# A causal mask added in PSUM by an identity product, in place of two VectorE mask operations (stick-breaking branch)

**Profiler page.** The page is one execution under the profiler, slowest core; times in us unless marked ns, Lnnn a source line. Parts: engine busy times, 40 slices in busy tenths (PEclk is TensorE's granted clock), DMA queues, the critical chain, the costliest instruction groups (busy, mean ns, idle before and its releaser), DMA issues.

```text
span 1413.8 us, 18510 instructions
## 1 busy us (share of the span) xinstructions
PE 1349.3 (95%) x7297; PEld 1129.9 (80%) x7297; DVE 1007.9 (71%) x1475; ACT 699.8 (50%) x997; POOL 1.2 (0%) x9
## 2 busy tenths in 40 slices
PE   2799999999999999999989999999999999999997
PEld 1688887999877887888868888789987778788886
DVE  5788877487887757787756887756889767567553
ACT  2543335555667447334365333464456654644343
POOL 0000000000000000000000000000000000000000
PEclk9799999999999999999999999999999999999999
DMA  9999885654343544998828998738334455297550
GB/s 336 321 348 326 301 287 188 179 155 150 134 160 134 199 149 156 336 312 302 292 90 286 306 305 298 263 96 239 127 136 170 135 169 189 81 322 252 179 178 30
DMA packets 211078, 304.48 MB, mean 215 GB/s; under 512 B 12039, under 2 KB 145935, under 8 KB 210992
## 3 DMA queue, kind: packets, MB, share of 16 engines
q1 hardware_dynamic: 208024, 300.68, 63.3%
q10 hardware_dynamic: 2968, 2.62, 0.6%
HBM read 302.19 MB, written 1.07 MB: 215 GB/s over the span
## 4 chain that ended last, share of the span: by engine, by line
PE 83%; DVE 7%; ACT 4%; issue 3%; DMA 2%; SPq 1%; ACTq 0%; DVEq 0%
PE ps L1382 24%; PE ps L1384 24%; PE ps L1383 24%; ACT w_hi L606 2%; PE ps L1578 2%; DMA arena<-in_ada_w 1%; PE ps L1479 1%; DVE w_lo L897 1%; PE ps L1395 1%; PE ps L1550 1%; PE ps L1791 1%; PE ps L1599 1%; DVE arena L940 1%; DVE x L985 1%; DVE arena L970 1%
## 5 line engine op out<-in xcount | busy, mean ns | idle before, releaser
L897 DVE TENSOR_TENSOR w_lo<-w_raw,w_hi 128x2048 fp32r<-128x2048 f32 x204 | 466.2, 2288 | 145.2 <-ACT w_hi L606 144.5
L606 ACT ACTIVATE w_hi<-w_raw 128x2048 fp32r<-128x2048 f32 x204 | 389.8, 1911 | 184.2 <-PE ps L1384 144.7
L1382 PE MATMUL ps<-w_hi,h_hi 128*128 128x512 f32 (+2 forms) x1056 | 410.9, 389 | 12.2 <-DVE h_lo L948 12.2
L1384 PE MATMUL ps<-w_hi,h_lo 128*128 128x512 f32 (+2 forms) x1056 | 401.0, 380 | 0.0
L1383 PE MATMUL ps<-w_lo,h_hi 128*128 128x512 f32 (+2 forms) x1056 | 400.9, 380 | 0.0
L1382 PEld LDWEIGHTS ps<-w_hi,h_hi 128*128 128x128 f32 x1056 | 200.8, 190 | 52.7 <-issue 14.9
L1384 PEld LDWEIGHTS ps<-w_hi,h_lo 128*128 128x128 f32 x1056 | 200.8, 190 | 38.1
L1383 PEld LDWEIGHTS ps<-w_lo,h_hi 128*128 128x128 f32 x1056 | 201.2, 191 | 36.9 <-issue 1.9
L1382 PE MATMUL ps<-w_hi,act_hi 128*128 128x512 f32 x480 | 189.7, 395 | 7.9 <-DVE act_lo L1031 7.9
L1384 PE MATMUL ps<-w_hi,act_lo 128*128 128x512 f32 x480 | 188.1, 392 | 0.0
L1383 PE MATMUL ps<-w_lo,act_hi 128*128 128x512 f32 x480 | 188.0, 392 | 0.0
(11 more groups left out here) (205 smaller groups left out, 1277.1 us busy)
## 6 DMA issues: line engine op xcount, KB each, us to landing
arena<-in_ada_w SPq DMA_DIRECT2D x52, 1024.0 KB, 7.6
w_raw<-in_w_in SPq DMA_DIRECT2D x104, 512.0 KB, 4.4
w_raw<-in_ffn_w_gate SPq DMA_DIRECT2D x88, 512.0 KB, 3.9
w_raw<-in_ffn_w_up SPq DMA_DIRECT2D x88, 512.0 KB, 4.9
w_raw<-in_ffn_w_down SPq DMA_DIRECT2D x88, 512.0 KB, 4.4
arena<-in_ada_w SPq DMA_DIRECT2D x40, 512.0 KB, 6.4
w_raw<-in_w_branch SPq DMA_DIRECT2D x24, 512.0 KB, 4.8
w_raw<-in_w_out SPq DMA_DIRECT2D x16, 512.0 KB, 4.0
```

The lines of the kernel that those rows point to most:

```text
L606: act.activation(w_hi[:, u % RING, :], w_raw[:, u % RAW, :], ACT.Copy).then_inc(hi_ready, 1)
L897: dve.tensor_tensor(w_lo[:, u % RING, :], w_raw[:, u % RAW, :], w_hi[:, u % RING, :].bitcast(F32), ALU.subtract).then_inc(lo_ready, 1)
L1382: pe.matmul(out_, lh, rh, start=first, stop=False, skip_group_check=True)
L1384: return pe.matmul(out_, ll, rh, start=False, stop=last, skip_group_check=True)
```

**Timings so far.**

- time, median of 3 runs (lowest, highest): 1416.21 us (1415.47, 1416.4)
- profiled execution: time, span: 1415.57 us, 1413.8 us
- TensorE matmul busy: 1349.3 us, 95%
- VectorE busy: 1007.9 us, 71%
- ScalarE busy: 699.8 us, 50%
- granted TensorE clock, mean: 0.984
- DMA, first of 40 slices; mean over the span: 336 GB/s; 215 GB/s

**Task.**

```python
z = jnp.einsum('bhqd,bhkd->bhqk', qh[:, :, s0:s1], kh[:, :, :s1]).astype(jnp.float32) * scale
strict = jnp.arange(s1)[None, :] < jnp.arange(s0, s1)[:, None]
log_keep = jnp.where(strict, jax.nn.log_sigmoid(-z), 0.0)
later = lax.cumsum(log_keep, axis=3, reverse=True) - log_keep
w = jnp.where(strict, jnp.exp(jax.nn.log_sigmoid(z) + later), 0.0)
outs.append(jnp.einsum('bhqk,bhkd->bhqd', w.astype(vh.dtype), vh[:, :, :s1]))
```

**Modification.** VectorE no longer adds -1e30 to its copy of z and no longer multiplies softplus(z) with a 0/1 mask. Instead TensorE adds 0 or -1e30 to the two diagonal blocks of z in PSUM, as the last product of each score group: identity times a 128x128 strict mask, both in fp32r, read twice by a broadcast, 256 columns written. softplus of -1e30 is 0 and the later exponential is 0, so both masks are had from this one. The two 128x384 constants become one of 128x128; VectorE makes fp32r copies of it and of the identity once, ahead of the first mixing.

```diff
--- before.py
+++ after.py
@@ -141,8 +141,9 @@
         ident = sb("ident", [P, P])
         neg_tri = sb("neg_tri", [P, P])
         neg_ones = sb("neg_ones", [P, P])
-        causal01 = sb("causal01", [P, 3 * P])
-        causal_neg = sb("causal_neg", [P, 3 * P])
+        strict_neg = sb("strict_neg", [P, P])
+        strict_r = sb("strict_r", [P, P], F32R)
+        ident_r = sb("ident_r", [P, P], F32R)
         cmp_neg = sb("cmp_neg", [P, TOK, NCMP])
         cmp_01 = sb("cmp_01", [P, TOK, NCMP])
         ln_t = sb("ln_t", [P, 2, DEPTH * NSUB * KC])
@@ -308,6 +309,7 @@
         p_ready = sem("p_ready")
         mid_done = sem("mid_done")
         mask_done = sem("mask_done")
+        strict_ready = sem("strict_ready")
         pt_ready = sem("pt_ready")
         pv_done = sem("pv_done")
         y_hi = sem("y_hi")
@@ -796,7 +798,7 @@
             for i in range(2):
                 act.dma_start(bias[:, HEADS * i:HEADS * i + HEADS, :],
                               bass.AP(tensor=sc.tensor, offset=i * 8 * 384, ap=[[1, P], [384, 8], [1, 256]])).then_inc(setup_in[2], 16)
-            for dst, src in ((neg_tri, "k_negtri"), (causal01, "k_causal01"), (causal_neg, "k_causalneg")):
+            for dst, src in ((neg_tri, "k_negtri"), (strict_neg, "k_strictneg")):
                 act.dma_start(dst[:, :], A[src]).then_inc(const_in, 16)
             act.dma_start(cmp_neg[:, :, :], A["k_cmpneg"]).then_inc(const_in, 16)
             act.dma_start(cmp_01[:, :, :], A["k_cmp01"]).then_inc(const_in, 16)
@@ -812,7 +814,7 @@
                 ffn(l, 0)
                 boundary(l, 0, FFN_UNITS)
                 act.preload_act_table_set(EXP_TANH)
-                act.wait_ge(const_in, 6 * 16)
+                act.wait_ge(const_in, 5 * 16)
                 for p in range(MIX_UNITS):
                     v = kind_at(p)
                     if p < QKV_UNITS:
@@ -1120,10 +1122,8 @@
                     if n >= 26:
                         dve.wait_ge(mid_done, l * NJ + n - 1)
                     dve.scalar_tensor_tensor(out=job_p[:, b, :], in0=ps[:, SB + b, 0:3 * P], scalar=0.0,
-                                             in1=job_s[:, b, :], op0=ALU.max, op1=ALU.add)
-                    dve.tensor_tensor(job_z[b], ps[:, SB + b, 0:3 * P], causal_neg[:, :], ALU.add).then_inc(s_read, 1)
-                    dve.wait_ge(s_read, l * NJ + n + 1)
-                    dve.tensor_tensor(job_p[:, b, :], job_p[:, b, :], causal01[:, :], ALU.mult).then_inc(p_ready, 1)
+                                             in1=job_s[:, b, :], op0=ALU.max, op1=ALU.add).then_inc(p_ready, 1)
+                    dve.tensor_copy(job_z[b], ps[:, SB + b, 0:3 * P]).then_inc(s_read, 1)
                     return
                 if kind == "a":
                     own.done(dve.tensor_tensor(st[:, 4:6], st[:, 4:6], st[:, 6:8], ALU.add))
@@ -1139,6 +1139,7 @@
 
                 dve.wait_ge(mid_done, l * NJ + n + 1)
                 dve.wait_ge(pv_done, l * NJ + n - 1)
+                dve.wait_ge(s_read, l * NJ + n + 1)
                 dve.tensor_tensor(job_t[:, n % 2, :], ps[:, sums_bank(n), 0:3 * P], job_z[n % 2], ALU.add).then_inc(mask_done, 1)
 
             def pair_out(l, n):
@@ -1220,8 +1221,11 @@
             for l in range(DEPTH):
                 ffn(l, 0)
                 boundary(l, 0, FFN_UNITS)
-                dve.wait_ge(const_in, 6 * 16)
+                dve.wait_ge(const_in, 5 * 16)
                 dve.wait_ge(setup_in[2], 32)
+                if l == 0:
+                    dve.tensor_copy(strict_r[:, :], strict_neg[:, :])
+                    dve.tensor_copy(ident_r[:, :], ident[:, :]).then_inc(strict_ready, 1)
                 for p in range(MIX_UNITS):
                     v = kind_at(p)
                     if p == 0:
@@ -1537,11 +1541,16 @@
                     for e in range(2):
                         hs = slice(DH * e, DH * e + DH)
                         q, k = cq[hs, h // 2, :], ck[hs, h // 2, :]
-                        pe.matmul(ps[:, SB + e, 0:S], k[:, 0:P], q, start=True, stop=True)
+                        pe.matmul(ps[:, SB + e, 0:S], k[:, 0:P], q, start=True, stop=False, skip_group_check=True)
                     for e in range(2):
                         hs = slice(DH * e, DH * e + DH)
                         q, k = cq[hs, h // 2, :], ck[hs, h // 2, :]
-                        pe.matmul(ps[:, SB + e, S:S + P], k[:, P:2 * P], q[:, P:2 * P], start=True, stop=True).then_inc(sc_done, 1)
+                        pe.matmul(ps[:, SB + e, S:S + P], k[:, P:2 * P], q[:, P:2 * P], start=False, stop=False, skip_group_check=True)
+                    pe.wait_ge(strict_ready, 1)
+                    for e in range(2):
+                        z = ps[:, SB + e, 0:S + P].rearrange("p (a b) -> p a b", b=P)
+                        pe.matmul(z[:, 0:3:2, :], ident_r[:, :], strict_r[:, :].unsqueeze(1).to_broadcast([P, 2, P]),
+                                  start=False, stop=True, skip_group_check=True).then_inc(sc_done, 1)
                     return
                 for e in range(2):
                     hs = slice(DH * e, DH * e + DH)
@@ -1663,7 +1672,7 @@
                 ffn(l, 0)
                 h_columns(l, 1, 0)
                 sum_cols(ada_acc, 2 * KC, KC, mods_before(l, 1), last=False)
-                pe.wait_ge(const_in, 6 * 16)
+                pe.wait_ge(const_in, 5 * 16)
 
                 def value_unit(p, t, between=None):
 
@@ -1861,10 +1870,7 @@
     out = {"k_ident": np.eye(P)}
 
     out["k_negtri"] = -(p[:, None] >= p[None, :]).astype(np.float32)
-    before = (p[:, None] < p[None, :]).astype(np.float32)
-    one = np.ones((P, P), np.float32)
-    out["k_causal01"] = np.concatenate([before, one, before], 1)
-    out["k_causalneg"] = np.where(out["k_causal01"] > 0, 0.0, NEG)
+    out["k_strictneg"] = np.where(p[:, None] < p[None, :], 0.0, NEG)
     t = p[:, None, None] + P * np.arange(TOK)[None, :, None]
     ok = np.arange(NCMP)[None, None, :] * CMP_STRIDE + CMP_BLOCK - 1 <= t
     out["k_cmp01"] = ok.astype(np.float32)
```

**After the run.** Change in run time: -0.35%.

| | before | after |
|---|---|---|
| median of six runs each, side by side | 1416.12 us | 1410.74 us |
| lowest to highest | 1415.47 to 1417.77 us | 1409.65 to 1414.01 us |
| profiled execution: time, span | 1415.57 us, 1413.8 us | 1414.01 us, 1412.2 us |

The ratio is 0.9965, 95% interval 0.9953 to 0.9977: faster by 0.35%, where no measurable change was forecast, and 1410.74 us lies under the range of 1413.7 to 1418.4 us. The profiled execution of after is its slowest of the six.

A forecast was written before the change was run, and what follows sets the result against it. TensorE, busy for 95% of the span, was taken to bound the stretches where the change acts. Products 3.0 plus copies 0.1, minus waits 3.0 and constants 0.2, gave -0.1 us: 1416.1 us, range 1413.7 to 1418.4.

The forecast's parts named there:

- Where the change acts: Third-branch running sums at each layer's last pair: mask work counts only in four TensorE waits, 4.0 us in all.
- Added on TensorE, all of it on the path: Two fp32r products of 256 columns for each of eight pairs, all lengthening the path: 3.0 us.
- At the other six pairs nothing is won: Third-branch pairs other than each layer's last: TensorE does not wait there, so removing mask work gains nothing.
- the forecast's 1.5: Last pair of each layer: second running sum about 1.5 us earlier, twice, 3.0 us of the 4.0.
- The price of the product: Mask products on TensorE: 0.12 us each, 0.31 us first after an fp32 group; 0.37 us a pair, 3.0 us for eight.
- The larger price named for the other side: Mask products: fp32r/fp32 switch costs at both edges, weights reload unhidden, 0.7 us a pair, 1419.1 us; chance of slower 0.07.
- VectorE's two copies: Two 128x128 copies on VectorE, made once, outside any wait seen: 0.1 us allowed.
- The constants: Loads at the kernel's opening: 320 KB less, up to 1.0 us of DMA time, counted as 0.2 us gained.

The follow-up runs named there:

- the second trace of after: The changed kernel run again with no edit, timed against the kernel before: 1411.11 us, ratio 0.9978 (0.9969 to 0.9988).

**Why the prediction was wrong.**

**The main cause of the gain.** VectorE's third operation per job, the multiplication with the 0/1 mask, kept TensorE waiting at the last pair of heads of each layer; without it the waits, 4.0 us in the rows of TensorE, are gone. With an operation of the same length put back in its place, and the mask product kept, the kernel took 1414.68 us, ratio to before 1.0001 (0.9991 to 1.0011), against 1411.11 us and 0.9978 (0.9969 to 0.9988) for the changed kernel on the same chip. The third-branch stage of a layer went from 45.53 us to 44.19 us with the change and to 45.92 us with the operation put back.

**Where the change acts: right.** The prediction said that TensorE bounds the stage and that VectorE's mask work counts only where TensorE waits for it, at the last pair of each layer. The only waits that went are those four.

**"Added on TensorE, all of it on the path": wrong; this is the step that failed.** The forecast removed 1.5 us of waiting a layer at the last pair, which leaves about 0.5 of the 1.98 us, and then charged the time of all products in full, 3.0 us. But the products stand on TensorE ahead of that wait: they make TensorE come 0.99 us later to the last pair, and this delay first fills what is left of the wait. With an operation of the same length put back in VectorE's work, so that TensorE waits as before, the products lengthened a layer's stage by only 0.39 us (45.92 us against 45.53), and the first wait shrank from 1.60 to 1.01 us. The wait that the forecast's gain leaves was measured without the products: with VectorE's third operation removed at the last pair only, the stage took 43.87 us, with it removed everywhere 43.22 us, so 0.65 us a layer was left, 1.3 us in all. The forecast counted both this wait and the products that fill it.

**"At the other six pairs nothing is won", and VectorE's start held fixed: wrong without the products, nearly right with them.** The prediction took the first VectorE operation at the last pair to start where it did (457.02 us in the trace) and moved only what follows. But VectorE comes to the last pair out of a row of work without a pause: from the masks of the pair before it goes straight into the gated sums of the second branch and the weight split. The start of this work, the weight split's start and the distance between them, in the trace of before and of after:

```
before   441.50   447.19   5.69 us
after    442.42   446.92   4.50 us
```

So it is done 1.19 us earlier relative to its begin. In the kernel before, ScalarE waits for VectorE right behind this row of work, and VectorE then for ScalarE's half of the weight split, before it comes to the last pair (the timeline of before, idle time and releaser in brackets):

```profile
451.51 0.53 ACT L731 ACTIVATE arena<-arena 128x384 f32<-128x384 f32 x1 [3.25 <-DVE arena L1142]
...
454.81 2.29 DVE L897 TENSOR_TENSOR w_lo<-w_raw,w_hi 128x2048 fp32r<-128x2048 f32 x1 [2.87 <-ACT w_hi L606]
```

The whole chain moves up, and the last pair's first operation starts 40.66 us into the stage instead of 41.48. TensorE meanwhile arrives 0.99 us later, because of its own products, and no wait is left. Without the products the last pair is worth 1.66 us a layer, near the forecast's 1.5, and the three pairs before it the 0.65 us above, where the forecast had nothing. With the products either of the two, VectorE's earlier start or TensorE's later arrival, is enough for that wait. By an estimate from the traces TensorE would wait 0.02 us if VectorE kept its third operation at the three pairs before: the running sum would be free 42.47 us into the stage, and TensorE reaches it at 42.45 us. No run has this combination.

**The price of the product: the right kind of cost, too large; 3.0 us forecast, 1.9 us measured.** The prediction charged 0.12 us for a product of 256 columns and up to 0.31 us for the first after an fp32 group, 0.37 us a pair. The 0.31 us was misread: in the chain of waits it reaches from 290.07 us to the product's modelled end, and the timeline of before has the next product's start 0.22 us after its own, 0.10 us more than in a row of its kind:

```profile
290.00 0.38 PE L1382 MATMUL ps<-h_hi,w_hi 128*128 128x256 f32 x1
290.22 0.28 PE L1383 MATMUL ps<-h_lo,w_hi 128*128 128x256 f32 x1
290.34 0.28 PE L1384 MATMUL ps<-h_hi,w_lo 128*128 128x256 f32 x1
```

Leaving the product out of the changed kernel, where no wait is left, shortened a layer's stage of four pairs by 0.97 us, 0.24 us a pair: as much as two products at 0.12 us and nothing for the change of kind. The 0.1 us that the first product takes longer behind the score products (64 rows) was paid before as well, by the transposes or running sum behind them: the transposes took 0.31 us to the next start, and 0.24 us after. A switch that only moves from one instruction to the next is no cost. The larger price named for the other side does not come out of its own sum either: 0.7 us a pair gives 1418.7 us, not 1419.1.

**Sum of the stage.** Forecast 3.0 - 3.0 = 0; measured 2.7 us, the same in three traces that keep the changed kernel's third-branch code. Counted without the products the gain is 4.6 us and the products then cost 1.9; counted with the waits still there the products cost 0.8 us and the removal then gives 3.5. Of the 2.7 us, 1.0 is the products' lower price, 1.3 the wait that they fill, and 0.3 that the last pair gave 3.3 us and not 3.0.

**VectorE's two copies: 0.1 us allowed, nothing seen.** They take 0.22 us each at 264.2 and 264.4 us, and between 240 and 285 us the matched matmuls of before and after drift by 0.01 us.

**The constants: the forecast's 0.2 us can't be seen.** Both old constants loaded beside the new one: 1410.68 us, ratio 0.9976 (0.9967 to 0.9986), as without them. The kernel before with the small constant alone: ratio 1.0008 (0.9997 to 1.0018).

**The range was too narrow for what the clock does.** The first comparison gave 5.4 us, the longer one on another chip 3.1 us by its ratio (1.7 to 4.4 us). The stage gives 2.7 us. That alone, 1413.4 us from 1416.12, would have been just under the range, and the rest of the 5.4 us widened the miss. For the rest no work of the change was found: outside the stage the matched matmuls of before and after drift against each other by 1.5 to 1.6 us wherever one of the traces has a stretch of 3.4 us at a granted clock of 0.50 that the other lacks. At any other place after the first 62 us it is 0.6 us or less; in the opening they swing by about 1 us, and at 62 us they stand within 0.3 us. Two executions of the same changed kernel had such stretches at partly different places (235.7 us in one, 346.3 and 1029.0 us in the other), and the trace with the old constants kept had two fewer and was 3.9 us shorter. TensorE's own activity does not tell them apart: from 230 to 236 us it is busy 3.86 us in the trace of before and in both of the changed kernel, and only in one of the three does the clock fall there. The Trainium skill, page "TensorE: Matmul & The Clock Gate", section "What's actually happening", says that the gate's window runs free and is not reset when a kernel starts; by that rule the same program meets it at other places in each execution, and the two traces of one kernel agree with it. The kernel before ran from 1415.47 to 1417.77 us in its six first runs and from 1410.28 to 1418.5 us in 34 later ones. Six runs each thus showed a difference whose second half is likely scatter; that the change itself lowers the number of half-clock stretches was not shown and stays open.

**A step that held.** The forecast gave the copy of z the length of the masked add that it replaces. The trace has 0.55 us for both. The Trainium skill, page "VectorE: DVE Perf Modes", section "Why PSUM operands drop a tier", says that fp32 operands in PSUM keep VectorE at its lowest rate, which agrees.

**What to carry to other kernels.**

Price a removed operation by asking when its engine would start the next critical piece without it, not only how much shorter the last wait gets: an engine without pauses carries the time of operations removed earlier to the place where somebody waits. Do not add up a gain that leaves a wait and a cost that falls on the engine that waits: the cost fills the wait first. Price an added matmul by its columns, and look at the instruction behind it before charging a switch between kinds, because it may have been paid there already. For a change worth less than 0.3% match the two traces' matmuls over the changed stage: here it repeated to 0.02 us wherever no half-clock stretch fell into it, while whole runs of one kernel spread over 8 us.

**What the runs showed of the hardware.**

- A half-clock stretch of 3.4 us cost this kernel 1.5 to 1.6 us where TensorE was busy throughout, and TensorE shows no idle time in it: products of 128x128 by 256 columns start every 0.21 us at a granted clock of 0.50 and every 0.12 us at 1.00. In two executions of one kernel some of them lay at other places.
- The opening did not care for the clock: half clock for 20.5 us (before), for 17.1 us (after) or for no stretch (the second trace of after), and at 62 us the three traces stood within 0.6 us of each other.
- Two fp32r products of 128x128 by 256 columns between fp32 groups cost 0.24 us where TensorE had no wait left behind them, though the rows give each a weight load of 0.19 us. Where TensorE still waited at the last pair, the products of all four pairs together cost 0.39 us.
